# The opening of a two-block transformer kernel: input and first two weight slabs loaded in halves, with identity products between

### What is the reference?

```python
h = rms_norm(x, norm_g[l]).astype(x.dtype)      # x: 1 x 256 x 1024, float32
z = jnp.einsum('bsd,dn->bsn', h, w_in[l])        # w_in: 1024 x 9216, float32
```

### What does the change do?

The input `x` is loaded in two column halves instead of two row blocks. The order of the loads becomes left half of `x`, slabs 0 and 1, right half of `x`, slab 2 and on. The first two slabs are cast and subtracted in halves (two of their four row blocks each, top and bottom), each half with semaphores of its own. TensorE gets ten identity products, two ahead of the transpose of the gain, three behind it, five behind the left transposes; the left transposes come first, the right ones lie between the top and the bottom half of slab 1. ScalarE takes slab 2's cast ahead of the right half's copies, VectorE the statistics and slab 2's subtraction ahead of the right half's low parts. (Declarations of semaphores are left out here.)

```diff
+WARM_UP = (2, 3, 5)
...
         @block.sync
         def _(sp_):
-            for t in range(TT):
-                sp_.dma_start(h[:, t, :], A["x"][0, t * P:(t + 1) * P, :]).then_inc(x_landed, 16)
+            def x_columns(n):
+                cols = slice(n * CW, (n + 1) * CW)
+                for t in range(TT):
+                    sp_.dma_start(h[:, t, cols], A["x"][0, t * P:(t + 1) * P, cols]).then_inc(x_landed[n], 16)
 
             def load(k, top, bottom, halves=2):
 
@@ -346,7 +351,8 @@
                 for q, src in enumerate((top, bottom)):
                     dst = raw[:, k % SLOTS, :].rearrange("p (k n) -> p k n", n=CW)
                     dst = dst[:, 2 * q:2 * q + 2, :] if halves == 2 else dst[:, :, q * FW:(q + 1) * FW]
-                    sp_.dma_start(dst, src).then_inc(landed[k % SLOTS], 16)
+                    done = top_landed[k] if k < 2 and q == 0 else landed[k % SLOTS]
+                    sp_.dma_start(dst, src).then_inc(done, 16)
 
             def rows(w, kt, nkt, col, width=CW):
                 return w[kt * P:(kt + nkt) * P, col].rearrange("(k p) n -> p k n", p=P)
@@ -373,9 +379,10 @@
 
             w_in = A["w_in"][0]
             start = pair_order(18)
-            square(0, w_in, [(W_IN_COLS[c], half) for c, half in start[:4]])
-
-            square(4, w_in, [(W_IN_COLS[c], half) for c, half in start[4:]])
+            x_columns(0)
+            square(0, w_in, [(W_IN_COLS[c], half) for c, half in start[:2]])
+            x_columns(1)
+            square(2, w_in, [(W_IN_COLS[c], half) for c, half in start[2:]])
             order2 = plain_order(2)
             square(2 * WR, A["ret_w_o"][0], [(c * CW, half) for c, half in order2])
             square(2 * WD, A["diff_w_o"][0], [(c * CW, half) for c, half in order2])
@@ -729,11 +736,37 @@
 
 
             pe.wait_ge(pool_ready, 1)
+
+            def warm_up(n):
+                for _ in range(n):
+                    mm_(att[1][:, 0:P], ident[:, :], ident[:, :], start=True, stop=True)
+
+            warm_up(WARM_UP[0])
             pe.wait_ge(norm_g_landed, 16)
             nc.tensor.transpose(att[0][:, 0:KT], gain_rows[0:KT, :], ident[0:KT, 0:KT]).then_inc(gain_t, 1)
-            pe.wait_ge(x_landed, 32)
-            for b in range(4):
-                fill(b, of(h), (2 * b, 2 * b + 1))
+            warm_up(WARM_UP[1])
+
+            def x_fills(n):
+                pe.wait_ge(x_landed[n], 32)
+                for b in (2 * n, 2 * n + 1):
+                    fill(b, of(h), (2 * b, 2 * b + 1))
+
+            def split_slab(k, between):
+                for kt in range(SLAB_K):
+                    if kt == 0:
+                        pe.wait_ge(top_lo, k + 1)
+                        pe.wait_ge(tp_lo, 1)
+                    if kt == 2:
+                        between()
+                        pe.wait_ge(lo_ready, k + 1)
+                        pe.wait_ge(tp_lo, 2)
+                    for t in range(TT):
+                        last = part(acc[k], aT_hi, aT_lo, k, kt, (kt,), t, kt == 0, False)
+                        if kt == SLAB_K - 1:
+                            last.then_inc(half_done, 1)
+
+            x_fills(0)
+            warm_up(WARM_UP[2])
 
 
             def score(bank, lhs, rhs, base, dk):
@@ -746,11 +779,12 @@
             first_order = pair_order(18) + [(c, half) for c in range(18, 24) for half in range(2)]
             for s, (c, half) in enumerate(first_order):
                 Th, Tl = (aT_hi, aT_lo) if c < WR or WD <= c < WO else (bT_hi, bT_lo)
-                if s in (0, 1):
-                    pe.wait_ge(tp_lo, 2)
-                elif s == 2:
-                    pe.wait_ge(tp_lo, 4)
+                if s < 2:
+                    split_slab(s, lambda: x_fills(1) if s == 1 else None)
+                    continue
                 split = None
+                if s == 2:
+                    split = lambda kt: (tp_lo, kt // 2 + 1)
                 if c in (WR, WD, WO):
                     split = lambda kt: (tp_lo, {WR: 4, WD: 8, WO: 12}[c] + kt // 2 + 1)
                 slab(s, c, half, Th, Tl, split=split)
@@ -1082,7 +1116,7 @@
                 if k >= SLABS:
                     return
                 slot = k % SLOTS
-                act.wait_ge(landed[slot], 32 * (k // SLOTS + 1))
+                act.wait_ge(landed[slot], 32 * (k // SLOTS + 1) - (16 if slot < 2 else 0))
                 if k >= SLOTS:
                     act.wait_ge(half_done, 2 * (k - SLOTS + 1) + late)
                 A_(whi[:, slot, :], raw[:, slot, :], ACT.Copy).then_inc(hi_ready, 1)
@@ -1120,10 +1154,26 @@
             act.dma_start(gain_rows[0:KT, :], A["norm_g"][0].rearrange("(k p) -> k p", p=P)).then_inc(norm_g_landed, 16)
             nc.scalar.preload_act_table_set("exp_and_others")
             act.wait_ge(gain_ready, 1)
-            for k in range(2):
-                for b in (2 * k, 2 * k + 1):
-                    fill_hi(b, aT_hi, (2 * b, 2 * b + 1), "norm_g")
-                cast(k)
+            def x_hi(b):
+                fill_hi(b, aT_hi, (2 * b, 2 * b + 1), "norm_g")
+
+            def cast_top(k):
+                act.wait_ge(top_landed[k], 16)
+                A_(whi[:, k, 0:2 * CW], raw[:, k, 0:2 * CW], ACT.Copy).then_inc(top_hi, 1)
+
+            def cast_bottom(k):
+                act.wait_ge(landed[k], 16)
+                A_(whi[:, k, 2 * CW:], raw[:, k, 2 * CW:], ACT.Copy).then_inc(hi_ready, 1)
+
+            x_hi(0)
+            cast_top(0)
+            x_hi(1)
+            cast_bottom(0)
+            cast_top(1)
+            cast_bottom(1)
+            cast(2)
+            x_hi(2)
+            x_hi(3)
             for s in range(2 * FIRST_CHUNKS):
                 for c in range(QD, QD + 4):
                     if s == 2 * c + 2:
@@ -1189,7 +1239,8 @@
                         fill_hi(12 + 2 * n + q, bT_hi[:, kt:kt + 2, :], None)
                 if s == 2 * FIRST_CHUNKS - 1:
                     exit_hi(16, 0, "ffn1a")
-                cast(s + AHEAD)
+                if s:
+                    cast(s + AHEAD)
                 if s == LAM_STEP:
                     act.wait_ge(lsum_ready, 1)
                     A_(lexp[:, :], lpair[:, :], ACT.Exp).then_inc(lexp_ready, 1)
@@ -1442,14 +1493,33 @@
             dve.wait_ge(gain_t, 1)
             V.tensor_copy(gain[:, 0:KT], att[0][:, 0:KT]).then_inc(gain_ready, 1)
             dve.wait_ge(gain_ready, 1)
-            for k in range(2):
-                for b in (2 * k, 2 * k + 1):
-                    fill_lo(b, aT_hi, aT_lo, (2 * b, 2 * b + 1), "norm_g")
-                low(k)
-            for t in range(TT):
-                for n in range(2):
+            def x_lo(b):
+                fill_lo(b, aT_hi, aT_lo, (2 * b, 2 * b + 1), "norm_g")
+
+            def low_top(k):
+                dve.wait_ge(top_hi, k + 1)
+                V.tensor_tensor(wlo[:, k, 0:2 * CW], raw[:, k, 0:2 * CW], whi[:, k, 0:2 * CW].bitcast(F32),
+                                ALU.subtract).then_inc(top_lo, 1)
+
+            def low_bottom(k):
+                dve.wait_ge(hi_ready, k + 1)
+                V.tensor_tensor(wlo[:, k, 2 * CW:], raw[:, k, 2 * CW:], whi[:, k, 2 * CW:].bitcast(F32),
+                                ALU.subtract).then_inc(lo_ready, 1)
+
+            x_lo(0)
+            low_top(0)
+            x_lo(1)
+            low_bottom(0)
+            low_top(1)
+            low_bottom(1)
+            for n in range(2):
+                dve.wait_ge(x_landed[n], 32)
+                for t in range(TT):
                     stats_half(t, n)
             stats_close(RS_X)
+            low(2)
+            x_lo(2)
+            x_lo(3)
             def heads8(v):
                 return v.rearrange("p (g d) -> p g d", d=DDK)
 
@@ -1549,7 +1619,8 @@
                     residual(WO, 0, 1.0, lambda t: done(2 * WO + 1, t))
                 if s == 2 * FIRST_CHUNKS - 1:
                     exit_lo(16, 0, "ffn1a")
-                low(s + AHEAD)
+                if s:
+                    low(s + AHEAD)
                 if s == LAM_STEP:
                     dve.wait_ge(small_landed, 16 * 8)
                     step(V.tensor_scalar(dqk_s[:, 0:1], dqk_g[:, 0:1], DDK ** -0.5, None, ALU.mult))
```

More of the change, by code:

```diff
@@ L259, in build @@
         small_landed = sem("small_vectors_landed")
-        x_landed = sem("x_landed")
+        x_landed = [sem("x_left_landed"), sem("x_right_landed")]
+        top_landed = [sem("first_slab_top_landed"), sem("second_slab_top_landed")]
+        top_hi = sem("slab_top_high"); top_lo = sem("slab_top_low")
         x_again = sem("x_again")
```

### What did one profiled run look like?

The page is one execution under the profiler, slowest core; times in us unless marked ns, Lnnn a source line. Parts: engine busy times, 40 slices in busy tenths (PEclk is TensorE's granted clock), DMA queues, the critical chain, the costliest instruction groups (busy, mean ns, idle before and its releaser), DMA issues.

```text
span 1342.4 us, 17904 instructions
## 1 busy us (share of the span) xinstructions
PE 1317.1 (98%) x7398; PEld 1137.3 (85%) x7398; DVE 873.9 (65%) x988; ACT 625.4 (47%) x760; POOL 100.3 (7%) x141
## 2 busy tenths in 40 slices
PE   7999999999999999999999999999999989999997
PEld 5878877888888888999988888998888887988886
DVE  5555676766677655886677755567666556776663
ACT  5354576534455533325455543445554346455540
POOL 4123111001000002110000000000000101100000
PEclk9999999999999999999999999999999989999999
DMA  8644544555656655320455664556556521665550
GB/s 314 166 154 156 174 141 142 173 188 190 208 185 196 209 194 187 126 64 1 157 187 191 193 214 157 188 162 214 187 182 197 170 82 62 205 201 192 189 171 32
DMA packets 164912, 224.84 MB, mean 167 GB/s; under 512 B 7473, under 2 KB 105857, under 8 KB 164832
## 3 DMA queue, kind: packets, MB, share of 16 engines
q1 hardware_dynamic: 163168, 220.23, 50.8%
q0 software_dynamic: 1648, 3.47, 1.0%
q10 hardware_dynamic: 16, 0.00, 0.0%
HBM read 222.62 MB, written 1.05 MB: 167 GB/s over the span
## 4 chain that ended last, share of the span: by engine, by line
PE 95%; DVE 3%; ACT 1%; DMA 1%; issue 0%; SPq 0%; POOLq 0%; DVEq 0%; POOL 0%; ACTq 0%
PE acc L595 14%; PE acc L652 14%; PE acc L597 14%; PE acc L596 14%; PE att L652 8%; PE acc L650 7%; PE att L650 4%; PE att L887 4%; PE acc L626 2%; PE acc L628 2%; PE acc L630 2%; PE tp L673 1%; DVE wlo L1380 1%; PE att L951 1%; ACT whi L1088 1%; DMA raw<-in_w_in_dram 1%
## 5 line engine op out<-in xcount | busy, mean ns | idle before, releaser
L1380 DVE TENSOR_TENSOR wlo<-raw,whi 128x2048 fp32r<-128x2048 f32 x208 | 474.6, 2290 | 171.3 <-ACT whi L1088 171.2
L1088 ACT ACTIVATE whi<-raw 128x2048 fp32r<-128x2048 f32 x208 | 395.0, 1913 | 101.9 <-PE acc L597 91.4
L652 PE MATMUL acc<-aT,whi 128*128 128x512 f32 x832 | 292.3, 393 | 0.0
L650 PE MATMUL acc<-aT,wlo 128*128 128x256 f32 x832 | 233.7, 281 | 0.0
L652 PEld LDWEIGHTS acc<-aT,whi 128*128 128x128 f32 x832 | 155.8, 187 | 34.9
L595 PE MATMUL acc<-whi,aT 128*128 128x512 f32 x448 | 179.1, 400 | 2.5 <-DVE wlo L1380 2.5
L597 PE MATMUL acc<-wlo,aT 128*128 128x512 f32 x448 | 175.5, 392 | 0.0
L596 PE MATMUL acc<-whi,aT 128*128 128x512 f32 x448 | 175.3, 391 | 0.0
L652 PE MATMUL att<-aT,whi 128*128 128x512 f32 x448 | 158.5, 393 | 0.0
L650 PEld LDWEIGHTS acc<-aT,wlo 128*128 128x128 f32 x832 | 157.2, 189 | 0.0
L595 PE MATMUL acc<-whi,hT_hi 128*128 128x512 f32 x352 | 137.3, 390 | 0.0
(11 more groups left out here) (304 smaller groups left out, 1757.5 us busy)
## 6 DMA issues: line engine op xcount, KB each, us to landing
raw<-in_ffn_w_gate_dram SPq DMA_DIRECT2D x88, 512.0 KB, 4.1
raw<-in_ffn_w_up_dram SPq DMA_DIRECT2D x88, 512.0 KB, 5.1
raw<-in_ffn_w_down_dram SPq DMA_DIRECT2D x88, 512.0 KB, 4.7
raw<-in_w_in_dram SPq DMA_DIRECT2D x72, 512.0 KB, 4.8
raw<-in_conv_w_pw_dram SPq DMA_DIRECT2D x24, 512.0 KB, 4.6
raw<-in_w_kv_dram SPq DMA_DIRECT2D x16, 512.0 KB, 4.9
raw<-in_ret_w_o_dram SPq DMA_DIRECT2D x8, 512.0 KB, 4.8
raw<-in_diff_w_o_dram SPq DMA_DIRECT2D x8, 512.0 KB, 4.3
```

The source lines that it names most:

```text
L650: mm_(bank[:, 0:T], wlo[:, slot, cols], aT_hi[:, kt, :], start=half == 0 and j == 0, stop=False, skip_group_check=True)
L652: last = mm_(bank[:, :], whi[:, slot, cols], aT[:, kt, :, :].rearrange("p a n -> p (a n)"), start=False, stop=half == 1 and j == SLAB_K - ...
L1088: A_(whi[:, slot, :], raw[:, slot, :], ACT.Copy).then_inc(hi_ready, 1)
L1380: V.tensor_tensor(wlo[:, slot, :], raw[:, slot, :], whi[:, slot, :].bitcast(F32), ALU.subtract)\
```

### What were the times without the change?

| | |
|---|---|
| time, median of 3 runs (lowest to highest) | 1343.77 us (1343.33 to 1344.73) |
| the profiled execution's own time, its span | 1344.22 us, 1342.4 us |
| TensorE (PE) busy | 1317.1 us, 98% of the span |
| VectorE (DVE) busy | 873.9 us, 65% |
| ScalarE (ACT) busy | 625.4 us, 47% |
| DMA, mean over the span | 167 GB/s; 380 to 395 GB/s from 6.0 to 16.7 us |
| chain that ended last, by engine | PE 95%, DVE 3%, ACT 1%, DMA 1% |
| TensorE busy from 0 to 13.5 us | 4.18 us, 17 products and transposes |

### What happened to the run time?

The edit hardly moved the run time (-0.37%).

The changed kernel takes 1338.52 us (median of 5 executions, 1337.62 to 1339.30) against 1343.91 us of the kernel before (5 executions, 1343.33 to 1344.73): ratio 0.9963, 95% interval 0.9952 to 0.9973, so it is faster by 0.27% to 0.48%. The traced execution took 1338.52 us, its span is 1336.6 us. A second series on one chip, with the changed kernel unaltered, gave 1339.29 us against 1343.90 us, ratio 0.9966 (0.9954 to 0.9979).

The account below looks back on a forecast made before the run. The path to the first product, then nearly always busy TensorE, bounds the kernel. A 4.55 us earlier start less 1.0 for right transposes leaves 3.55, or 5.0 with quick pace; likeliest 4.2, so 1339.6 us, range 1338.2 to 1341.8.

Parts of the forecast that it names:

- whatever the opening wins carries to the end: Whole kernel: TensorE is busy 98% of the span after the first product, so gains or losses of the first slabs persist.
- the first product would start at about 9.0 us: Opening: first product of slab 0 at about 9.0 us in place of 13.55 us, 4.55 us earlier.
- the landing: Opening loads: at 2.70 us per megabyte, left input half lands near 4.67 us, top of slab 0 at 6.0 us.
- half of the cast and half of the subtraction stand in the path: Ahead of the first product: half a cast takes 0.96 us and half a subtraction 1.15 us.
- the quick pace was as likely as not: First products at 0.23 us, if about 3 us of work ahead suffices: gain 5.0 us; held about equally likely.
- The slow products before: Opening of the kernel before: eight first products at 0.43 us instead of 0.23, a loss of about 1.45 us.
- the right transposes: Eight transposes added to TensorE's stream: estimated 1.0 us at the quick pace, against 1.97 us at the slow one.
- slab 2 would land as before: Opening loads: slab 2 lands at 14.5 us; its cast, subtraction and the right copies finish by about 20.4 us.
- the later halves: Opening: later halves are ready before TensorE wants them; TensorE reaches slab 2 at about 21 us.
- The strongest way to the slower side: Opening: slow pace through slab 0's 24 products and the transposes, plus a late half's 1.5 us wait; near 1345.9 us.
- The likeliest case: Whole kernel: gain of 4.2 us, ending at 1339.6 us.
- a slow start: Opening without the quick pace: first product 4.55 us earlier, less 1.0 us for the right transposes, gain 3.55 us.

### Why was the prediction right, and where its steps were off?

The main cause of the measured outcome is the earlier first product: it started at 9.48 us in one trace of the changed kernel and at 10.79 us in another, against 13.55 us before. Together with the quick pace of the first products (worth 1.41 us) and less the eight transposes of the right input half, which now stand behind the first product (0.87 us), this gives 4.61 us in the first trace, where an instruction some 1,050 us later is 4.65 us earlier; for the other the sum is 2.76 + 1.38 - 0.87 = 3.27 us, and 3.34 us are found. Nothing between the opening and that instruction gives any of it back.

- That whatever the opening wins carries to the end held: TensorE is busy 98% of the span before and 99% after, and the lead won in the first 20 us stands unchanged at about 1,060 us.
- That the first product would start at about 9.0 us was too early. The step that failed is the landing: the left half of the input at 4.67 us and the top half of slab 0 at 6.0 us, at the steady rate of 2.70 us for a megabyte. The left transposes began at 5.16 and 5.33 us, which is nearly the whole delay in the first trace, and ScalarE waited for the slab until 8.42 us in the second. From 3 to 5 us the traffic ran at 238 and 299 GB/s in one trace and at 215 and 270 in the other, against 385 in both before. With the kernel before's loads and only the identity products added it ran at 410 and 397 GB/s, and with the new loads and no identity products at 201 and 264, so it is not TensorE's early work that slows it. The slow stretches go with the column halves of the input. With the right half loaded straight behind the left one the first stretch lasted longer (215, 225 and 277 GB/s from 4 to 7 us). A second one, 311 to 340 GB/s from 10.5 to 12 us, where the right half is due in the changed kernel, was then absent (397 to 422 GB/s). Why these halves load slowly is open.
- That half of the cast and half of the subtraction stand in the path held: 1.05 and 1.23 us against the 0.96 and 1.15 forecast. With the first two slabs cast and subtracted whole, behind the whole left half, the first product came 2.9 us later in one pair of traces and 3.1 us in another, 1.9 us of it by the longer cast and subtraction, and the median rose to 1344.01 us, no gain at all.
- That the quick pace was as likely as not was too cautious: both traces show every product at 0.23 us. The identity products did much for it: in the trace without them twelve products ran at 0.43 us, and that kernel took 1341.89 us, a gain of 0.18% in place of 0.37%. Three of its eleven executions were as fast as the changed kernel, untraced, so that they are needed each time is not shown. The prediction named only work done ahead; a pause counts too, since with the right half loaded early the same identity products were followed by a pause of 3.35 us, the granted clock fell to 0.50, and six products were slow.
- The slow products before numbered seven, not eight, and cost 1.41 us in place of the 1.45 forecast (eight at a loss of 0.20 us would have been 1.6); the right transposes cost 0.87 us in place of 1.0.
- That slab 2 would land as before missed, about 15.7 and 16.8 us in place of 14.5; it cost nothing, since TensorE shows no wait from its first product to 60 us in either trace, so the later halves were ready in time as forecast.
- The strongest way to the slower side, slow products throughout slab 0, did not come about. Half of it is seen in the trace without the identity products: twelve of the 24.
- The likeliest case, 4.2 us, is less than what was measured by the medians, 5.4 us and 4.6 us in two series, though inside both intervals (3.6 to 6.5 and 2.8 to 6.2 us). It was the middle between a slow start, 3.55 us, and a quick one, 5.0 us. The quick one came, its lead was cut to 4.65 and 3.34 us by the late landing, and the traces hold a further gain of 1.2 and 2.7 us at about 1,080 us; so that the total came this near is in part luck. That gain was not foreseen: at about 1,080 us TensorE pauses 2.9 us and then, in six of eight traces, runs at half clock for a time that varies by execution. The same work took 24.6 us there in the one trace of the kernel before, 23.5 and 21.9 us in two of the changed one. That the change shortens it is not shown.

Could the clock alone be the cause? With the identity products put into the kernel before and nothing else changed it took 1341.31 us, 2.3 us less by the medians (ratio 0.9988, 0.9979 to 0.9996), against 5.4 us for the whole change (0.9963, 0.9952 to 0.9973). In its trace the pace gives 1.43 us of a lead of 2.06 us. The two parts help each other: in the one trace of the earlier first product without the identity products it begins with twelve slow products in place of seven.

### What carries over to other kernels?

In a kernel whose TensorE is busy from the first product to the end, every microsecond ahead of that product counts in full. Halve the pieces that stand in series there (transfer, cast, subtraction), load first only what the first product needs, and see that TensorE works without a long pause until then. Judge such a change by more than one trace of each kernel: here the landing of the first slab alone moved the first product by 1.3 us between two executions of the same program.

### What did the runs show of the hardware?

The number of products at the slow pace went with what TensorE did before them: seven after sixteen transposes and a pause of 2.46 us, twelve after eight transposes and a pause of 3.30 us, none where identity products ran until 0.2 us before; the first two counts are of one trace each. The pace was also kept over a pause of 1.36 us behind identity products, and lost over one of 3.35 us. The Trainium skill, page "TensorE: Matmul & The Clock Gate", section "What's actually happening", says that one kernel can start with 6, 11 or 14 slow products in different executions. By that a count from a single trace is uncertain. No run here shows it for one program: the counts of 6, 7 and 12 are of three programs, and the two programs that were traced twice had none both times.

After a pause of 2.9 us in the middle of the program the clock fell in six of the eight traces and not in two. A stretch of the same work took between 21.9 and 24.6 us for that, a spread of half the gain that was being measured.

The traffic of the first microseconds is not steady. Busy times by stretch of the changed kernel again (columns as above):

```profile
3.00:4.00 1.00, 1.00 (x6) 1.00 (x6) 0.17 (x1) 0.00 (x0) 0.00 (x0) 1.00 0.82 215
4.00:5.00 1.00, 0.58 (x3) 0.28 (x2) 0.00 (x0) 0.00 (x0) 0.00 (x0) 1.00 0.85 270
5.00:6.00 1.00, 0.67 (x3) 0.67 (x4) 0.00 (x0) 0.00 (x0) 0.00 (x0) 1.00 1.03 340
```

The kernel with the right input half loaded straight behind the left one, the same columns:

```profile
5.00:6.00 1.00, 1.00 (x7) 1.00 (x6) 0.00 (x0) 0.41 (x2) 0.00 (x0) 1.00 0.81 225
```

In the changed kernel again the DMA engines are busy 0.82 of the time at 215 GB/s and 1.03 at 340 GB/s: fewer bytes for the same busy time. With the input loaded as whole rows of 4 KB there was no such dip in two traces (385 and 410 GB/s from 3 to 4 us); with the input in column halves (rows of 2 KB) it was there in all six (195 to 295 GB/s), and it lasted longer where both halves came first. Short rows alone do not explain it: the slabs are loaded in rows of 2 KB too (512 columns of 4 bytes), and in the kernel before they ran at 367 to 405 GB/s from 6 to 16 us. What makes the dip is open.
